# Strip 0 cut in halves, twelve matmuls of ones first, a new order of the first block's products, gates and loads, rows of 416

### What does this kernel compute?

```python
xn = x * rsqrt(mean(x * x, -1) + 1e-6) * norm1_g
x_a, x_b, g_a, g_b = split(xn @ w_in, ...)                 # 1024 columns each
c = conv_b + sum(conv_w[k] * shifted(x_a, k) for k in range(4))
r, i = sigmoid(c @ w_r + b_r), sigmoid(c @ w_i + b_i)      # 8 heads of 128 x 128
a = exp(8 * r * log_sigmoid(lam))
h = scan(a, sqrt(1 - a * a) * i * c)                       # h[t] = a[t] h[t-1] + ...
merged = sigmoid(g_a) * (h @ w_br_a) + sigmoid(g_b) * (pool(x_b) @ w_br_b)
x = x + merged @ w_out
x = x + (silu(xn2 @ w_g) * (xn2 @ w_u)) @ w_down           # xn2: normed again, 2816 wide
```

### What was edited?

- Strip 0 is loaded, rounded and subtracted as two halves, each with its own semaphores; x part 1 is now issued by SP like the others.
- Twelve matmuls of ones, 128 columns each, run on TensorE before the first product, into bank 7, which nobody reads then.
- Loads: the raw strips 1 and 2 come ahead of the tokens, and strip 3 between tokens 1 and 2; the gate weights are issued behind raw load 8, the tables later still.
- TensorE's order in block 0 was product 0, 1, spread, 2, 3, gates 0 to 2, product 4 with gates 3 in it, 5, 6, 7. It is product 0, 1, 2, 3 with the spread in it, 4, gates 0, 1, product 5, gates 2, 3, product 6, 7.
- On ScalarE two table loads are called for by hand with one-element instructions; strips 1 to 3 are rounded around the first token squares. On VectorE, strips 2 and 3 are subtracted before the norms, strip 4 inside the first convolution, 5 behind the second.
- Rows of `xh` and `xl` are 416 elements apart where they were 414, and begin at element 2.

```diff
-    out = [("xa", 0), ("xa", 1), ("n1", 0), ("xa", 2), ("xa", 3)]
-    for p in range(1, QUADS + 1):
+    out = [("xa", 0), ("xa", 1), ("xa", 2), ("n1", 0), ("xa", 3), ("xa", 4)]
+    for n in range(4):
+        out += [("gr", n), ("gi", n)]
+        if n == 1:
+            out.append(("xa", 5))
+    out += [("xa", 6), ("xa", 7)]
+    for p in range(2, QUADS + 1):
...
-RAWS = EARLY[:2] + [("t", 0, q) for q in range(4)] + EARLY[2:] + ...
+RAWS = EARLY[:3] + [("t", 0, 0), ("t", 0, 1), EARLY[3], ("t", 0, 2), ("t", 0, 3)] + EARLY[4:] + ...
...
-        xh, xl = sb("xh", [P, KT, W], f32r), sb("xl", [P, KT, W], f32r)
+        xh, xl = sb("xh", [P, KT, ROW], f32r), sb("xl", [P, KT, ROW], f32r)
...
+        def cols(t, k, first=0, last=W):
+            return t[:, k, LEAD + first:LEAD + last]
...
             sp.dma_start(cst[:], dcst).then_inc(consts_in, 16)
-            load_x(0, 0)
-            for k in range(2, KT):
+            for k in range(KT):
                 load_x(0, k)
-            for n in range(1, RAW):
+            for n in range(1, 5):
                 raw(n)
             sp.dma_start(eye[:], deye).then_inc(eye_in, 16)
+            for n in range(5, 9):
+                raw(n)
+            sp.dma_start(gw[:], dgw).then_inc(gates_in, 16)
+            raw(9)
             sp.dma_start(init[:], dinit).then_inc(tables_in, 16)
             sp.dma_start(tab[:], dtab).then_inc(tables_in, 16)
-            for n in range(RAW, 7):
-                raw(n)
-            sp.dma_start(gw[:], dgw).then_inc(gates_in, 16)
-            for n in range(7, NE + 4):
+            for n in range(10, NE + 4):
                 raw(n)
...
             pe.wait_ge(setup, 1)
...
+            for _ in range(WARM):
+                nc.tensor.matmul(ps[:, 7, 0:P], ones[:], ones[:], start=True, stop=True)
+            for n in range(3):
+                project(n)
+            project(3, {3: ((spread, 0),)})
+            project(4)
+            pe.wait_ge(gates_in, 16)
+            gates(0)
+            gates(1)
+            project(5)
+            gates(2)
+            gates(3)
+            project(6)
+            project(7)
...
-            act.dma_start(wraw[:, 0, :], dw[0]).then_inc(raw_in[0], 16)
-            act.dma_start(x[:, 1, :], dx[0, 1]).then_inc(x_in[1], 16)
+            act.dma_start(wraw[:, 0, 0:HALF], dw[0, :, 0:HALF]).then_inc(half_in, 16)
+            act.dma_start(wraw[:, 0, HALF:STRIP], dw[0, :, HALF:STRIP]).then_inc(raw_in[0], 16)
             act.wait_ge(setup, 1)
+            A(warm[:, 1:2], epsc[:], ACT.Exp)
+            act.wait_ge(half_in, 16)
+            A(ring[:, 0, 0, 0:HALF], wraw[:, 0, 0:HALF], ACT.Copy).then_inc(half_hi, 1)
             act.wait_ge(consts_in, 16)
+            for k in range(3):
+                scaled(0, k)
+            act.wait_ge(raw_in[0], 16)
+            A(ring[:, 0, 0, HALF:STRIP], wraw[:, 0, HALF:STRIP], ACT.Copy).then_inc(w_hi, 1)
+            scaled(0, 3)
             act.wait_ge(lam_exp, 1)
             A(lac[:, 3, :], lac[:, 2, :], ACT.Exp, scale=-1.0).then_inc(lam_exp, 1)
-            split_hi(0)
-            for k in range(KT):
+            for k in range(4, KT):
                 scaled(0, k)
             split_hi(1)
-            for q in range(4):
-                token_square(0, q)
+            split_hi(2)
+            A(warm[:, 2:3], epsc[:], ACT.Sqrt)
+            token_square(0, 0)
+            token_square(0, 1)
+            split_hi(3)
+            token_square(0, 2)
+            token_square(0, 3)
             token_roots(0)
-            split_hi(2)
             norms(0)
-            for n in range(3, NE):
+            for n in range(4, NE):
                 split_hi(n)
...
-            split_lo(0)
-            for k in range(KT):
+            for k in range(5, KT):
                 scaled_lo(0, k)
-            split_lo(1)
+            for n in (1, 2, 3):
+                split_lo(n)
             token_norms(0)
-            split_lo(2)
-            dve.wait_ge(tables_in, 32)
-            conv(0)
-            split_lo(3)
+            conv_drain(0)
+            conv_first(0)
+            split_lo(4)
+            for i in (1, 2, 3):
+                conv_tap(0, i)
             conv(1)
-            split_lo(4)
+            split_lo(5)
             conv(2)
-            split_lo(5)
```

More of the change, by code:

```diff
@@ L34 @@
 STRIP = KT * P
+HALF = STRIP // 2
+WARM = 12
 PART = (0, P, 2 * P, W - P)
+LEAD = 2
+ROW = W + LEAD
 G1, CW0, CB, BR, BI, LAM, PSC, G2, GF = 0, 1, 5, 6, 7, 8, 9, 10, 11
@@ L78 @@
 NE = len(EARLY)
-RAWS = EARLY[:2] + [("t", 0, q) for q in range(4)] + EARLY[2:] + [("t", b, q) for b in range(1, NB) for q in range(4)] + LATER
+RAWS = EARLY[:3] + [("t", 0, 0), ("t", 0, 1), EARLY[3], ("t", 0, 2), ("t", 0, 3)] + EARLY[4:] + [("t", b, q) for b in range(1, NB) for q in range(4)] + LATER
 RAW_AT = {name: n for n, name in enumerate(RAWS)}
@@ L160, in build @@
         cst, tab, lac = sb("cst", [P, NCST, KT]), sb("tab", [P, NTAB]), sb("lac", [P, 7, KT])
-        epsc, warm = sb("epsc", [P, 1]), sb("warm", [P, 1])
+        epsc, warm = sb("epsc", [P, 1]), sb("warm", [P, 3])
         ps = ctx.enter_context(nc.psum_tensor("ps", [P, 8, 512], f32))
@@ L168, in build @@
         w_hi = sem("w_hi")
+        half_in, half_hi, half_lo = sem("half_in"), sem("half_hi"), sem("half_lo")
         setup, st_clear = sem("setup"), sem("st_clear")
@@ L219, in at @@
                 flat = (xh, xl)[q // 12][:].rearrange("p k c -> p (k c)")
-                return flat[:, W * KT // 12 * (q % 12):W * KT // 12 * (q % 12) + OWN]
+                return flat[:, OWN * (q % 12):OWN * (q % 12) + OWN]
             return at(2 * f), at(2 * f + 1)
@@ L339, in product, with full @@
                 return mm
-            def full(name, w, vh, vl, width, before=(), late=None, between=None):
-                wh, wl = weights(w)
+            def full(name, w, vh, vl, width, before=(), inside=()):
+                wh, wl = strip(w) if name == ("xa", 0) else weights(w)
                 free(name)
                 for k in range(KT):
-                    if between == k:
-                        gates(late)
+                    for job, n in dict(inside).get(k, ()):
+                        job(n)
                     for sm, v in dict(before).get(k, ()):
@@ L354, in each, with project @@
                 return {k: ((hi, first + k + 1), (lo, first + k + 1)) for k in range(KT)}
-            def project(n, late=None, between=None):
-                full(("xa", n), ("xa", n % KT), lambda k: xh[:, k, :], lambda k: xl[:, k, :], W,
-                     each(xn_hi, xn_lo, n) if n % KT == 0 else (), late, between)
+            def project(n, inside=()):
+                before = each(xn_hi, xn_lo, n) if n % KT == 0 else {}
+                if n == 0:
+                    before[0] += ((half_lo, 1),)
+                    before[KT // 2] += ((raw_used[0], 1),)
+                full(("xa", n), ("xa", n % KT), lambda k: cols(xh, k), lambda k: cols(xl, k), W, before, inside)
             def column_sum(kind):
@@ L383, in _ @@
             pe.wait_ge(setup, 1)
[L384 to L389, removed]
-                if p < QUADS:
[L391 to L394, removed]
+            for _ in range(WARM):
[12 more added lines that the diff above has]
+            project(7)
+            for p in range(2, QUADS + 1):
+                for n in range(4 * p - 4, 4 * p - 1):
+                    gates(n)
+                if p < QUADS:
+                    project(4 * p, {KT - 1 if p % 2 else KT - 2: ((gates, 4 * p - 1),)})
+                    if p % 2 == 0:
+                        spread(p // 2)
+                    for n in range(4 * p + 1, 4 * p + 4):
+                        project(n)
             def own_x(hi):
-                return lambda k: hi[:, k, own]
+                return lambda k: cols(hi, k, OWN0)
             def pooled(k):
@@ L413, in _ @@
             for k in range(KT):
-                full(("ga", k), ("ga", k), own_x(xh), own_x(xl), OWN, (), NH - 1, KT // 2 if k == 0 else None)
+                full(("ga", k), ("ga", k), own_x(xh), own_x(xl), OWN, (), {KT // 2: ((gates, NH - 1),)} if k == 0 else ())
             for k in range(KT):
@@ L417, in _ @@
             for k in range(KT):
-                full(("xb", k), ("xb", k), lambda k: xh[:, k, OWN0 - HALO:W], lambda k: xl[:, k, OWN0 - HALO:W], HALO + OWN)
+                full(("xb", k), ("xb", k), lambda k: cols(xh, k, OWN0 - HALO), lambda k: cols(xl, k, OWN0 - HALO), HALO + OWN)
             for m in range(AHEAD):
@@ L470, in scaled @@
                     done(("xa", b * KT - 1))
-                A(xh[:, k, :], x[:, k, :], ACT.Copy, scale=cst[:, G1, k:k + 1]).then_inc(xn_hi, 1)
+                A(cols(xh, k), x[:, k, :], ACT.Copy, scale=cst[:, G1, k:k + 1]).then_inc(xn_hi, 1)
             def square(kind, m):
@@ L612, in _ @@
                 if p < QUADS:
-                    A(warm[:], epsc[:], ACT.Sigmoid)
+                    A(warm[:, 0:1], epsc[:], ACT.Sigmoid)
```

(13 more changed lines are left out.)

### What did one profiled run look like?

One profiled execution on the slowest core, in us unless ns is written; L12 is line 12 of the kernel. 1 busy time (PEld: TensorE's weight loads), 2 busy tenths in 40 slices (PEclk: granted clock), 3 DMA queues, 4 the chain that ended last, 5 costly groups with the idle time before them and its releaser, 6 DMA issues.

```text
span 622.1 us, 10661 instructions; the slowest of 8 cores (617.2 to 622.1 us)
## 1 busy us (share of the span) xinstructions
PE 593.1 (95%) x3948; PEld 560.0 (90%) x3948; DVE 478.8 (77%) x786; ACT 394.5 (63%) x597; POOL 35.9 (6%) x117
## 2 busy tenths in 40 slices
PE   3799999999999999999999989999999999999993
PEld 3689689899898897899999979999999999999993
DVE  4297999999999999997989987777666666654523
ACT  5569898898898976968673364555545445444410
POOL 5101010011011001100000000000000000000000
PEclk9899999999999999999999989999999999999998
DMA  8948511421322000145494486554666555545502
GB/s 231 286 147 282 162 47 68 110 68 68 98 80 70 1 1 21 48 139 167 138 283 156 127 244 202 175 175 150 217 177 195 173 183 187 175 132 170 180 1 70
DMA packets 28562, 87.18 MB, mean 140 GB/s; under 512 B 3424, under 2 KB 9952, under 8 KB 28384
## 3 DMA queue, kind: packets, MB, share of 16 engines
q1 hardware_dynamic: 27648, 85.23, 43.9%
q10 hardware_dynamic: 864, 1.28, 0.8%
HBM read 85.26 MB, written 1.24 MB: 139 GB/s over the span
## 4 chain that ended last, share of the span: by engine, by line
PE 65%; DVE 17%; ACT 6%; issue 6%; DMA 5%; SPq 1%; DVEq 0%; ACTq 0%
PE ps L338 59%; PE ps L381 6%; DMA wraw<-dw 4%; DVE ring L688 4%; DVE ic L745 2%; DVE a L845 1%; ACT ring L461 1%; DVE ra L806 1%; DVE ra_odd L806 1%; DVE ic L788 1%; DMA wraw<-dt 1%; DVE xl L696 1%; DVE tb L726 1%; PE ps L373 1%; DVE ic L758 1%
## 5 line engine op out<-in xcount | busy, mean ns | idle before, releaser
L338 PE MATMUL ps<-xh,ring 128*128 128x414 f32 (+2 forms) x1296 | 303.7, 327 | 11.3 <-DVE xl L696 10.7
L338 PEld LDWEIGHTS ps<-xh,ring 128*128 128x128 f32 x1296 | 220.9, 190 | 18.6 <-issue 14.7
L338 PE MATMUL ps<-xl,ring 128*128 128x264 f32 (+2 forms) x720 | 206.1, 317 | 0.0
L688 DVE TENSOR_TENSOR ring<-wraw,ring 128x1024 fp32r<-128x1024 f32 x124 | 149.9, 1219 | 24.9 <-ACT ring L461 24.7
L338 PE MATMUL ps<-yh,ring 128*128 128x264 f32 x848 | 157.3, 285 | 1.2 <-DVE xl L1023 1.2
L461 ACT ACTIVATE ring<-wraw 128x1024 fp32r<-128x1024 f32 x124 | 128.3, 1048 | 20.1 <-DMA wraw<-dw 19.3
L338 PEld LDWEIGHTS ps<-yh,ring 128*128 128x128 f32 x848 | 132.8, 189 | 1.4 <-DVE ring L688 1.4
L338 PEld LDWEIGHTS ps<-xl,ring 128*128 128x128 f32 x720 | 128.2, 190 | 3.7 <-issue 3.1
L338 PE MATMUL ps<-yl,ring 128*128 128x264 f32 x424 | 120.8, 285 | 0.0
L745 DVE SCALAR_TENSOR_TENSOR ic<-tb,cst,ic 128x414 f32<-128x414 f32 x120 | 77.7, 647 | 5.7
L338 PEld LDWEIGHTS ps<-yl,ring 128*128 128x128 f32 x424 | 80.6, 190 | 0.0
(11 more groups left out here) (128 smaller groups left out, 517.8 us busy)
## 6 DMA issues: line engine op xcount, KB each, us to landing
wraw<-dw SPq DMA_DIRECT2D x123, 512.0 KB, 3.8
wraw<-dt SPq DMA_DIRECT2D x20, 512.0 KB, 4.6
x<-dx SPq DMA_DIRECT2D x39, 207.0 KB, 3.6
gw<-dgw SPq DMA_DIRECT2D x1, 1024.0 KB, 9.5
dy<-ra SPq DMA_DIRECT2D x4, 132.0 KB, 2.3
dy<-ra ACTq DMA_DIRECT2D x4, 132.0 KB, 2.7
wraw<-dw ACTq DMA_DIRECT2D x1, 512.0 KB, 5.9
x<-dx ACTq DMA_DIRECT2D x1, 207.0 KB, 7.5
```

The source lines that it names most:

```text
L338: mm = nc.tensor.matmul(out, wt[:, c * P:(c + 1) * P], v, start=(first and q == 0), stop=(last and q == 2))
L688: V.tensor_tensor(lo, wraw[:, r % RAW, :], hi.bitcast(f32), SUB).then_inc(raw_used[r % RAW], 1)
```

### How fast was the old version?

| | before |
|---|---|
| device time, median of 3 runs | 622.88 us (622.86 to 626.06) |
| the profiled execution | 623.87 us |
| its span on the slowest core | 622.1 us (cores 617.2 to 622.1 us) |
| granted TensorE clock, share of full | 0.987 to 0.993 over the cores |
| TensorE matmul busy | 593.1 us (95%) |
| VectorE busy | 478.8 us (77%) |
| ScalarE busy | 394.5 us (63%) |

### What was expected?

The prediction took ScalarE's and VectorE's chain, not TensorE's products, as the bound. A table load 0.9 us earlier plus a vanished 0.7 us wait moved the chain by 1.6 us; it forecast 621.0 us, range 618.3 to 623.3.

### Faster or slower?

Change in run time: +0.27%.

The changed kernel took 626.56 us in the median of 20 runs (623.62 to 686.44), the kernel before, run beside it, 624.58 us (20 runs). The ratio is 1.0027, with a 95% interval of 1.0014 to 1.0039: 0.27% slower, some 1.7 us. A part of the runs of either kernel, all those above 644 us, had one die at a lower granted clock; the ratio leaves them out. The profiled execution took 625.96 us; its slowest core spans 624.0 us, and the eight cores 616.6 to 624.0.

The account below looks back on a forecast made before the run.

Parts of the forecast that it names:

- ScalarE's and VectorE's chain between 49 and 71 us: Work on the first four heads and rounding block 1's x, from about 49 to 71 us, was to set the gain.
- the start of that chain: ScalarE's table load after the fourth head's sigmoids was to start at 47.9 us instead of 48.78, 0.9 us earlier.
- The first term: On TensorE in block 0, the sixth product and gates 2 were to be through at about 43.1 us.
- The second term: Block 0's tokens were to land some 2 us later than before, which the order was said to allow for.
- VectorE no longer waits for product 4: On VectorE in block 0, this was to remove ScalarE's 0.72 us wait for VectorE behind its table load.
- The 0.7 us that ScalarE waited for VectorE behind the table load: This ScalarE wait of 0.72 us was to go and move the chain by 0.7 us.
- TensorE's lead: Product 7 was to end near 55 us instead of 62, 7 us ahead; 5 us would become idle before product 8.
- the matmuls of ones and the halved strip would win nothing: At the start on TensorE, they were only to end product 0 earlier, which then waits for strip 1.
- No price in the rows of 416: The new rows of xh and xl were to cost nothing: 264-column matmuls already run at one rate from either tile.
- The strongest way to the slower side: Tokens behind two more strips bring norms 3 us later, VectorE's convolutions follow, TensorE restarts at a lower clock: 624.5 us.
- The lower clock that was to add to it: TensorE, idle before product 8, was to restart at a lower clock, as part of the slower outcome of 624.5 us.

### Why was the prediction wrong?

The main cause of the slower kernel is that block 0's norms come later. The change loads two more weight strips ahead of the last tokens. The last token is squared 4.36 us later (mean of eight cores, 21.53 to 25.89 us). The table load for the root now stands ahead of the squares and wins back 1.3 us of it; VectorE's first drain starts 2.67 us later. From there VectorE works without a wait up to the drain of product 4, on which the fourth head's gates hang, behind them ScalarE's table load (+2.73) and the second block's spread (+2.45). Made of the first two tokens alone, with everything still loaded in the changed order and the spread and two subtractions of strips moved to match, the norms came 3.4 us earlier, the spread 1.77 us earlier, and the kernel took 0.9991 of the time before instead of 1.0027.

The second cause is nearly as large at the spread: TensorE does the third head's gates behind product 5. They start at 44.0 us in the mean of the cores; before, they started at about 40.1. ScalarE waits for them for 3.7 us, and its two token squares and the fourth head's sigmoids stand behind. Moved ahead of product 5 with late norms they won nothing (1.0035), as their data and the fourth head's gates are then late; with early norms they won another 1.58 us at the spread, and the kernel took 0.9958. So neither cause alone gives back the whole loss, and the norms are the only one of the two whose removal alone wins.

- That the time hangs on ScalarE's and VectorE's chain between 49 and 71 us and not on the products was right: in all eight kernels the second block's spread came 25.3 to 25.9 us behind the table load.
- The step that failed is the start of that chain: the table load was forecast 0.9 us earlier and came 2.73 us later in the mean (47.75 to 50.48 us; on the slowest cores 48.78 and 51.76). It failed in two terms.
- The first term is the date at which TensorE is through the sixth product and the third head's gates, 43.1 us. From 17.3 us, five products of 4.55 us and a spread of 0.9 give 40.95 us, so the sum has 2.1 us left for the gates: six matmuls of 0.35 us. But the profile of the kernel before has four records for each head, twelve for three heads, 4.17 us. With them the sum gives 45.1 us and a table load at 49.9, behind the 48.78 of before. So by its own method the table load is 1.1 us late instead of 0.9 early, and even with the 0.7 us behind it no gain is left. On the slowest core the third head's gates were through at 47.1 us, the second product having started 1.2 us later than assumed.
- The second term is the tokens, set aside as "some 2 us later than before, which the order allows for". They were 4.4 us later, and the order did not allow for it. Two strips are 1.05 MB (2 x 128 x 1024 x 4 bytes), and at the 279 GB/s that the DMA engines moved between 12 and 20 us before the change, these are 3.8 us. The sum should also have gone from the last token through the root and the spread to VectorE's four convolutions of 3.2 us and four strips of 1.1 us, 17.4 us from the first drain to the drain of product 4, and taken the later of the two dates. The Trainium skill (DMA: Bandwidth & Descriptors, Specifications) gives about 358 GB/s as the HBM limit of one core. By that figure the strips would be an estimated 2.9 us; the measured rate decides.
- "VectorE no longer waits for product 4" was right as to VectorE, which waited 2.2 us in the mean before and not at all after, but the wait turned round. Now the fourth head's gates wait for VectorE's drain of product 4, whose bank they take, 2.39 us on the slowest core. Taking that wait away moved the second block's spread by 0.54 us, or by 1.04 us counted from the first drain.
- The 0.7 us that ScalarE waited for VectorE behind the table load did vanish, on all eight cores, but only 0.3 us of it arrived at the spread: from the first exponential to the spread it took 23.8 us before and 24.2 after.
- TensorE's lead was put at 7 us by the end of product 7. It was 2.3 us in the mean (61.1 to 58.8 us), and it went into idle time: TensorE then waits 4.5 us in one piece for VectorE ahead of the third gates of the second group, on the slowest core.
- That the matmuls of ones and the halved strip would win nothing because the second product waits for strip 1 held: after the change it still waited, 1.85 us on the slowest core, and without the ones the spread of the second block came no later (75.68 against 75.96 us). The kernel without them took 1.0002 of the time before, against 1.0027, with overlapping intervals, so whether they cost time stays open. The halved strip was not tried by itself.
- "No price in the rows of 416" missed a gain. The rows alone made the kernel 0.28% faster (0.9956 to 0.9988 of before), 0.55 us in each block. Only the 264-column matmuls of two kinds of tile had been compared, and none of 414 columns. Without this gain the change would have lost about 3.4 us (0.9972 to 1.0027) instead of 1.7.
- The strongest way to the slower side, named with 624.5 us, 1.6 above the 622.88 of before, has the right mechanism: norms 3 us later with VectorE's convolutions behind them. It meets the measured 1.7 us in part by luck, as it knew neither the place of the gates nor the gain of the rows. The lower clock that was to add to it did come, at 0.50 to 0.72 between 66 and 72 us on all eight cores. The chain that ended last runs through matmuls at that clock, and the 0.4 us between first exponential and spread may be its price; no run separates it.
- A part of the miss is the base: the prediction started from 622.88 us, the median of 3 runs of the kernel before, and 20 runs gave 624.58.

What stays open: from the fifth block's spread (+0.81 us) to the end (+1.06 us in the mean, +1.9 on the slowest core, +1.7 by the ratio) a few tenths to one us arise. The cores' waits ahead of the output projection are 0.2 to 3.7 us after (mean 2.1) and 0.5 to 1.7 before (mean 1.2); without the matmuls of ones they were 0 to 2.4 (mean 1.1). No run tests whether the difference comes from the change.

### What carries over to other kernels?

- Count an instruction's records in the profile before it goes into a sum: a head's gates were four records and not two, and 2.1 us of missing time turned a forecast loss into a forecast gain.
- When loads are reordered at a start that is bound by DMA, cost every load that is pushed back in bytes at the measured rate, and follow each one to the engine that needs it; filling a gap of the busiest engine with work whose data come first may starve the one that sets the pace.
- If another engine sets the pace of a stretch, the date to predict is when that engine can start, by each of the engines that it waits for, and the latest of these dates counts.
- Undo parts in pairs: an order of work that wins nothing while a date is late can win once the date is mended, and a change of many parts can hide a gain (here the rows) inside a loss.

### What did the runs show of the hardware?

Matmuls of the same 414 columns ran at different rates for different places of the moving tile. With rows 414 floats apart, beginning at element 0, they started every 189.6 ns at full clock; with rows 416 apart, beginning at element 2, every 185.7 ns (13.65 and 13.37 us for 72). The block period was 47.97 to 47.98 us in all seven kernels that had these rows, 48.52 in the one that had not. At half clock both started 345 ns apart. In the kernel before, the first product's matmuls are 345 ns apart from 9.8 to 15.8 us too, although the profile's granted clock reads 1.00 there; in that stretch the spacing, and not the clock column, shows the rate. The Trainium skill (TensorE: Matmul & The Clock Gate, "Wait — 56ns, not 53.3ns?") says that matmuls start N ÷ 1.2 GHz apart while the array is slow, and N ÷ 2.4 GHz and some 2.5 ns apart once fast. The first gives 345 ns for 414 columns, and the trace agrees. The second gives an estimated 175 ns, and here the measured 189.6 and 185.7 ns decide. Which of the two edits, the row's length or its first element, makes the difference was not tried.

TensorE's clock also fell where nothing had been planned for it. The stretches of TensorE on core 0 after the change (columns: stretch, length, busy and matmuls, granted clock, DMA share, GB/s):

```profile
62.00:66.00 4.00, 1.07 (x4) 0.91 0.79 308
66.00:72.00 6.00, 4.41 (x9) 0.50 0.38 89
```

And on core 6 before it:

```profile
62.00:66.00 4.00, 3.76 (x12) 1.00 0.34 139
66.00:72.00 6.00, 5.05 (x22) 1.00 0.65 161
```

After the 4.5 us of idle time the granted clock is at its lower level (0.50, 1.2 GHz); before the change there was no such wait and it stayed at 1.00. The start shows the same: the twelve matmuls of ones end at 6.56 us, TensorE idles 2.95 us, and product 0's matmuls are 345 ns apart from 10.3 to 14.0 us, with a granted clock of 0.50 from 12 to 14 us.
